# Layer 0's weight units by gathers with row numbers on all cores of a two-layer encoder trunk, with the bias rows stored in two parts

## The diff under test

The first eight units of `qkv` stay plain transfers of SyncE. All units behind them, `qkv`, `o0` and `pq0` included, are now gathered by Pool from one tensor with row numbers, in the order of the ring. The odd cores' row numbers lie past the end for all partitions but 8, so they load a sixteenth of each of these units. The row numbers themselves are loaded first among the constants, with a semaphore of their own. The bias rows no longer have a tile of their own: they lie in `bias1`, and their store is in two parts, maps 0 to 7 and maps 8 to 31, the second held back until slot 32's piece is consumed and the residual's sums are ready. These stores, the four bias loads and the loads of the small tensors behind them move from Pool to SyncE. The scores of the last three heads, what follows them, and O0's last turn and copy come one slot later, and the four multiplications by the query gain stand at successive slots in place of every other one.

```diff
@@ -61,7 +61,7 @@
 TAIL = 2
 
 WEIGHTS = [("qkv", 3 * D // NB), ("o0", D // NB), ("pq0", D // NB), ("kv", 1)]
-QUEUED = ("qkv", "o0", "pq0")
+STAGE0 = ("qkv", "o0", "pq0")
 
 QKV = (("k", 0), ("q", 0), ("q", 1), ("k", 1), ("v", 0), ("q", 2), ("k", 2), ("v", 1), ("q", 3), ("k", 3), ("v", 2), ("v", 3))
 QK_GROUPS = tuple(g for g, (kind, _) in enumerate(QKV) if kind != "v")
...
@@ -73,6 +73,7 @@
 OWN_WEIGHTS = ("bq", "o1", "pq1")
 OWN_UNITS = D * D // (P * UNIT)
 WIDTH = D // COPIES
+QUEUED = 8
 BLOCKS = WIDTH // NB
 PARTS = PH // COPIES
 PART_UNITS = OWN_UNITS // PARTS
...
@@ -116,13 +117,13 @@
 
 O0_SLOT = len(QKV) * PIECES
 U3_SLOT = O0_SLOT + 3 * PIECES
-SCORES = (28, 32, 36, 40, 44, 49, 54, 59, 68, 73, 78, 83, 90, 93, 96, 99)
-WEIGHS = (44, 46, 48, 51, 68, 70, 72, 74, 92, 94, 96, 98, 101, 104, 107, 110)
+SCORES = (28, 32, 36, 40, 44, 49, 54, 59, 68, 73, 78, 83, 90, 94, 97, 100)
+WEIGHS = (44, 46, 48, 51, 68, 70, 72, 74, 92, 94, 96, 98, 101, 105, 108, 111)
 MASK, LEAST, EXPS, COMBINE, TURN, COPY = 2, 4, 5, 6, 7, 10
 OUT, SQUARE = 3, 4
 SUBLN_MEAN, SUBLN_ROOT, SUBLN_SCALE = 5, 6, 7
-O0_TURNS = (60, 83, 106, 118)
-O0_COPIES = (63, 86, 109, 119)
+O0_TURNS = (60, 83, 106, 119)
+O0_COPIES = (63, 86, 109, 120)
 
 
 def at(slots, slot):
...
@@ -151,17 +152,14 @@
     _piece += _n * PIECES
     if _name != "pq0":
         _group += _n
-for _name in QUEUED:
+for _name in STAGE0:
     for _i in range(GROUPS[_name] * PIECES // 2):
         _ring(_name, _i)
 _ring_experts(0)
-FETCHED = (("kv", PIECES // 2), ("bq", OWN_UNITS), ("o1", OWN_UNITS), ("pq1", OWN_UNITS))
-FETCH0 = {}
-for _name, _n in FETCHED:
-    FETCH0[_name] = sum(n for name, n in FETCHED if name in FETCH0)
+BEHIND0 = (("kv", PIECES // 2), ("bq", OWN_UNITS), ("o1", OWN_UNITS), ("pq1", OWN_UNITS))
+for _name, _n in BEHIND0:
     for _i in range(_n):
         _ring(_name, _i)
-FETCHES = sum(n for _, n in FETCHED)
 _ring_experts(1)
 
 
...
@@ -173,9 +171,15 @@
             SPLIT_USED.append(PIECE0[_name] + _n + 1)
 
 
-def by_queue(name):
-
-    return name in QUEUED
+def by_queue(unit):
+
+    return unit < QUEUED
+
+
+FETCH_AT = {}
+for _unit, (_name, _i) in enumerate(RING_ORDER):
+    if not by_queue(_unit) and _name[0] not in "uv":
+        FETCH_AT[_name, _i] = len(FETCH_AT)
 
 
 FIRST_WIDE = RING_AT["u0", 0]
...
@@ -186,7 +190,7 @@
     _place = _unit % RING
     if _unit >= FIRST_WIDE:
         _place = WIDE_ORDER[(_unit - FIRST_WIDE) % WIDE]
-    _at = _place, by_queue(_name)
+    _at = _place, by_queue(_unit)
     _joined = _name[0] == "v" and not lone(int(_name[1]), RING_ORDER[_unit][1])
     _seen[_at] = _seen.get(_at, 0) + (not _joined)
     PLACE.append(_place)
...
@@ -303,7 +309,6 @@
             kT = sb("kT", [P, 4, 2, T], c=c)
             val = sb("val", [P, 2, 2, NB], c=c)
             with ExitStack() as c2:
-                brow_sb = sb("brow_sb", [P, RELS], c=c2)
                 lam = sb("lam", [P, 2, 2, HD], c=c2)
                 rel = sb("rel", [BUCKETS, MAPS], c=c2)
                 buckets = sb("buckets", [BUCKETS, RELS], c=c2)
...
@@ -429,6 +434,10 @@
             n = PLACE[unit]
             at, n = (raw, n) if n < RING else (wide_w, n - RING) if n < RING + SPLITS + 1 else (wide_h, n - RING - SPLITS - 1)
             return at[:, n:n + 2, :].rearrange("p a b -> p (a b)")
+
+        def brow(maps):
+
+            return bias1[maps, 1, :, :].rearrange("p m t -> p (m t)")[:, 0:RELS]
 
         def bias(q):
 
...
@@ -826,6 +835,8 @@
             a.wait_ge(p_turned, n + 1)
             if n >= 4:
                 a.wait_ge(pv_done, n - 3)
+            if n == 5:
+                a.wait_ge(brow_stored, 32)
             if n % 2 == 1:
                 pair = n % 4 // 2
                 nc.scalar.copy(bias1[:, n // 4, 2 * pair:2 * pair + 2, :],
...
@@ -867,8 +878,6 @@
                     turn_hi(a, S_O0, WINDOW_TILE, c)
 
         def least(v, n):
-            if n == 0:
-                v.wait_ge(brow_stored, 16)
             if n % 4 == 0:
                 v.wait_ge(bias_ready, n // 4 + 1)
             v.wait_ge(scored, n + 1)
...
@@ -1321,14 +1330,14 @@
                                          bass.IndirectOffsetOnAxis(ap=peers[layer]["lone"][:, x, y:y + 1], axis=0),
                                          bounds_check=2 * EXPERTS - 1, oob_is_err=False).then_inc(landing(unit), 16)
 
-        def fetch_pool(g, name, n):
-
-            for i in range(n):
+        def fetch_pool(g, name, first, n):
+
+            for i in range(first, n):
                 unit = RING_AT[name, i]
-                at = FETCH0[name] + i
                 wait_free(g, unit)
+                at = FETCH_AT[name, i]
                 g.indirect_dma_start(place(unit), None, d["fetched"], bass.IndirectOffsetOnAxis(ap=fetch[:, at:at + 1], axis=0),
-                                     bounds_check=FETCHES * P - 1, oob_is_err=False).then_inc(landing(unit), 16)
+                                     bounds_check=P * len(FETCH_AT) - 1, oob_is_err=False).then_inc(landing(unit), 16)
 
         def experts_dve(v, layer, mark, marked):
             b = peers[layer]
...
@@ -1402,6 +1411,10 @@
             for g in range(COPIES):
                 eng.dma_start(quarter(d["out"], BLOCKS * g + b), quarter(h_own, b)[half(g)]).then_inc(stored, 16)
 
+        def store_rows(eng, maps):
+            rows = maps.stop - maps.start
+            eng.dma_start(d["brow"][maps], brow(maps).unsqueeze(1).to_broadcast([rows, P // SKEW, RELS])).then_inc(brow_stored, 16)
+
         def own_end(v):
             for b in range(BLOCKS):
                 v.wait_ge(*((v1_half, 1), (v_done, SLOT0[1] + SLOTS[1]))[b])
...
@@ -1422,13 +1435,39 @@
         @block.sync
         def _(sp):
             sp.dma_start(ident[:, :], d["ident"]).then_inc(start_in, 16)
-            for unit, (name, i) in enumerate(RING_ORDER):
+            for unit, (name, i) in enumerate(RING_ORDER[:QUEUED]):
                 if unit < QUARTERS:
                     sp.dma_start(quarter(h, unit), quarter(d["x_window"], unit)).then_inc(x_in[unit], 16)
                     sp.dma_start(quarter(xf, unit), quarter(d["x_far"], unit)).then_inc(far_in[unit], 16)
-                if by_queue(name):
-                    wait_free(sp, unit)
-                    sp.dma_start(place(unit), d[name][i]).then_inc(landing(unit), 16)
+                sp.dma_start(place(unit), d[name][i]).then_inc(landing(unit), 16)
+            sp.wait_ge(brow_ready, 1)
+            store_rows(sp, slice(0, MAPS // KVH))
+            sp.wait_ge(brow_stored, 16)
+            for q in range(KVH):
+                if q == 1:
+                    sp.wait_ge(consumed, SCORES[1])
+                    sp.wait_ge(turned, QUARTERS * S_O0)
+                    sp.wait_ge(sq_ready, QUARTERS * (N_FAR + 1))
+                    store_rows(sp, slice(MAPS // KVH, MAPS))
+                    sp.wait_ge(brow_stored, 32)
+                if q >= 2:
+                    sp.wait_ge(own_bias, 2 * (q - 1))
+                for r in range(SKEW):
+                    src = bass.AP(d["brow"].tensor, q * (MAPS // KVH) * (P // SKEW) * RELS + P - 1 - r,
+                                  [[RELS - SKEW, P // SKEW], [P // SKEW * RELS, MAPS // KVH], [1, T]])
+                    sp.dma_start(bias(q)[r::SKEW], src).then_inc(bias_in[q], 16)
+            sp.wait_ge(bias_ready, KVH)
+            sp.dma_start(subk[:, :, :], d["subk"][0]).then_inc(subk_in, 16)
+            sp.wait_ge(consumed, PIECE0["o0"])
+            sp.dma_start(g_row[:, :], d["g_ffn0"].to_broadcast([P, D])).then_inc(g_in, 16)
+            sp.wait_ge(xg_ready, QUARTERS)
+            sp.wait_ge(s_min, HEADS)
+            sp.wait_ge(own_bias, 2 * KVH)
+            sp.dma_start(copies[:, :], d["copies"]).then_inc(copies_in, 16)
+            for q in range(COPIES):
+                sp.dma_start(g_last[half(q), :], d["g_ffn1"][:, q * WIDTH:(q + 1) * WIDTH].to_broadcast([OWN, WIDTH])).then_inc(g_last_in, 16)
+            sp.wait_ge(psc_done, 4)
+            sp.dma_start(subk[:, :, :], d["subk"][1]).then_inc(subk_in, 16)
             store(sp, 0)
             sp.wait_ge(stored, 16 * COPIES * BLOCKS)
 
...
@@ -1438,48 +1477,23 @@
             g.dma_start(buckets[:, :], d["buckets"]).then_inc(rel_in, 16)
             g.dma_start(rel[:, :], d["rel"]).then_inc(rel_in, 16)
             g.wait_ge(far_in[QUARTERS - 1], 16)
+            g.dma_start(fetch[:, :], d["fetch"]).then_inc(fetch_in, 16)
             g.dma_start(lam[:, :, :, :].rearrange("p a b e -> p (a b e)"), d["lam"].to_broadcast([P, 4 * HD])).then_inc(consts, 16)
             g.dma_start(gsub[:, :], d["subln"].to_broadcast([P, P])).then_inc(consts, 16)
             g.dma_start(sink[:, :, :].rearrange("p k m -> p (k m)"), d["sinks"]).then_inc(consts, 16)
             for to, name in ((gcol, "gcol"), (gf, "gf"), (gkv, "gkv"), (gb, "gb"), (iota, "iota"),
-                             (idle, "idle"), (fetch, "fetch"),
+                             (idle, "idle"),
```

(80 more changed lines are left out.)

## The computation

```python
def diff_attention(h, w_qkv, q_g, k_g, lam, subln_g, w_o, rel_table, layer_idx):
    q, k, v = jnp.split(h @ w_qkv, [qk_w, 2 * qk_w], axis=-1)
    q = rms_norm(q.reshape(B, S, DA_HEADS, 2, DA_HEAD_DIM), q_g) * (DA_HEAD_DIM ** -0.5)
    k = rms_norm(k.reshape(B, S, DA_HEADS, 2, DA_HEAD_DIM), k_g)
    ...
        s = jnp.einsum('bqhmd,bkhmd->bhmqk', qi, k).astype(jnp.float32)
        s = jnp.where(mask, s + bias, -jnp.inf)
        p = jax.nn.softmax(s, axis=-1)
        a = p[:, :, 0] - lam_full * p[:, :, 1]
        return jnp.einsum('bhqk,bkhe->bqhe', a.astype(v.dtype), v)
    ...
    o = rms_norm(o, subln_g) * (1.0 - lam_init)
    return o.reshape(B, S, DA_HEADS * DA_V_DIM) @ w_o

def peer(h, w_query, sub_keys, u, v):
    ...
        q = (xt @ w_query).reshape(PEER_TOKEN_BLOCK, PEER_HEADS, 2, PEER_HALF)
        sc = jnp.einsum('thpd,pnd->thpn', q, sub_keys)
        s_top, i_top = lax.top_k(sc, PEER_TOPK)
        ...
        a = jax.nn.gelu(jnp.einsum('thkd,td->thk', u[experts], xt))
        return jnp.einsum('thk,thkd->td', g * a, v[experts])

def reference(...):
    h = x
    h = h + diff_attention(rms_norm(h, a_norm), ...)
    h = h + peer(rms_norm(h, ffn_norm[0]), ...)
    k_sh, v_sh = shared_kv(h, kv_norm, kv_w, kv_k_norm)
    h = h + sliding_window_attention(rms_norm(h, b_norm), k_sh, v_sh, ...)
    h = h + peer(rms_norm(h, ffn_norm[1]), ...)
```

## The kernel as it stood

| what | us |
|---|---|
| time, median of 3 | 1466.2 (1465.64 to 1466.37) |
| the profiled execution's own time | 1464.43 |
| its span, core 0 | 1462.4 |
| spans of the computing cores 0, 2, 4, 6 | 1462.4, 1462.1, 1460.8, 1461.4 |
| spans of the idle cores 1, 3, 5, 7 | 1448.3, 1455.8, 1450.7, 1450.5 |

### Its profile

One profiled execution on the slowest core, in us unless ns is written; L12 is line 12 of the kernel. 1 busy time (PEld: TensorE's weight loads), 2 busy tenths in 40 slices (PEclk: granted clock), 3 DMA queues, 4 the chain that ended last, 5 costly groups with the idle time before them and its releaser, 6 DMA issues.

```text
span 1462.4 us, 12184 instructions; the slowest of 8 cores (1448.3 to 1462.4 us)
## 1 busy us (share of the span) xinstructions
PE 1155.0 (79%) x3960; PEld 566.8 (39%) x3960; DVE 840.6 (57%) x1536; ACT 423.5 (29%) x905; POOL 326.6 (22%) x306
## 2 busy tenths in 40 slices
PE   7899999999898877777777777778999475655555
PEld 5577777656543323322332232323544211111111
DVE  5667676456796666666645455455223874454545
ACT  6656667246431221221211111112241121111111
POOL 2201010000253212212221212234341253222230
PEclk9999999999999999999999999999999788677778
DMA  9996574379999999999999999999999999999997
GB/s 259 291 332 215 210 250 173 149 257 340 383 429 428 427 427 429 428 427 428 428 429 427 429 427 429 428 428 420 420 421 418 414 403 428 428 430 425 428 428 324
DMA packets 51551, 551.89 MB, mean 377 GB/s; under 512 B 6352, under 2 KB 6592, under 8 KB 9376
## 3 DMA queue, kind: packets, MB, share of 16 engines
q0 software_dynamic: 38352, 464.54, 76.0%
q1 hardware_dynamic: 12976, 86.32, 17.5%
q10 hardware_dynamic: 160, 0.26, 0.1%
HBM read 549.78 MB, written 1.31 MB: 377 GB/s over the span
## 4 chain that ended last, share of the span: by engine, by line
DMA 52%; PE 33%; DVE 6%; issue 5%; ACT 2%; POOL 0%; SPq 0%; POOLq 0%; DVEq 0%; ACTq 0%
DMA wide_w<-in_uv,idx 18%; DMA raw<-in_uv,idx 15%; DMA wide_h<-in_uv,idx 11%; PE ps L525 5%; PE ps L513 5%; PE ps L527 5%; PE ps L526 5%; PE ps L1390 5%; PE ps L1051 3%; DMA raw<-in_qkv 2%; DMA wide_w<-in_uv,lone 2%; DMA wide_h<-in_uv,lone 2%; PE ps L1040 2%; DVE wide_w L1345 1%; PE ps L767 1%
## 5 line engine op out<-in xcount | busy, mean ns | idle before, releaser
L1390 PE MATMUL ps<-raw,diag 128*128 128x512 f32 (+1 forms) x768 | 326.4, 686 | 140.2 <-ACT diag L1368 140.2
L1345 DVE CUSTOM_DVE_ANT_0 raw<-raw,xg 128x2048 f32<-128x2048 f32 x96 | 220.1, 2293 | 162.3 <-DMA raw<-in_uv,idx 162.1
L1372 ACT ACTIVATE ga<-ua,rstd 128x1 f32<-128x1 f32 x192 | 56.5, 294 | 671.3 <-DVE ua L1345 671.2
L1390 PEld LDWEIGHTS ps<-raw,diag 128*128 128x128 f32 (+1 forms) x768 | 114.5, 186 | 350.9 <-ACT diag L1368 221.1
L1390 PE MATMUL ps<-wide_w,diag 128*128 128x512 f32 (+1 forms) x384 | 161.8, 679 | 67.3 <-ACT diag L1368 66.6
L1390 PE MATMUL ps<-wide_h,diag 128*128 128x512 f32 (+1 forms) x384 | 161.9, 666 | 64.5 <-ACT diag L1368 59.9
L467 DVE TENSOR_TENSOR wlo<-raw,whi 128x1024 fp32r<-128x1024 f32 x122 | 148.3, 1222 | 87.0 <-ACT whi L460 85.6
L1313 POOL DMA_INDIRECT raw<-in_uv,idx x96 | 115.2, 1200 | 367.8 <-DVE ua L1345 177.1
L1345 DVE CUSTOM_DVE_ANT_0 wide_w<-wide_w,xg 128x2048 f32<-128x2048 f32 x48 | 110.0, 2292 | 81.5 <-DMA wide_w<-in_uv,idx 81.5
L1345 DVE CUSTOM_DVE_ANT_0 wide_h<-wide_h,xg 128x2048 f32<-128x2048 f32 x48 | 110.0, 2292 | 79.6 <-DMA wide_h<-in_uv,idx 79.6
L460 ACT ACTIVATE whi<-raw 128x1024 fp32r<-128x1024 f32 x122 | 127.5, 1057 | 85.8 <-PE ps L527 73.3
(11 more groups left out here) (263 smaller groups left out, 1071.5 us busy)
## 6 DMA issues: line engine op xcount, KB each, us to landing
raw<-in_qkv SPq DMA_DIRECT2D x48, 1024.0 KB, 15.3
raw<-in_o SPq DMA_DIRECT2D x16, 1024.0 KB, 4.9
raw<-in_pq SPq DMA_DIRECT2D x16, 1024.0 KB, 11.2
bias_sb<-bias_rows POOLq DMA_DIRECT2D x32, 128.0 KB, 10.3
raw<-in_uv,idx POOLq DMA_INDIRECT x96, 31.2
h<-in_x_window SPq DMA_DIRECT2D x4, 256.0 KB, 10.1
xf<-in_x_far SPq DMA_DIRECT2D x4, 256.0 KB, 11.0
g_row<-in_g_ffn POOLq DMA_DIRECT2D x1, 1024.0 KB, 4.9
```

Source lines behind the costliest of these rows:

```text
L1345: nc.vector.tensor_tensor_reduce(out=rows, in0=rows, in1=xg[:, :], scale=1.0, scalar=0.0, op0=ALU.mult, op1=ALU.add, accum_out=b["ua"][:, ...
L1372: nc.scalar.activation(b["ga"][:, k:k + 1], b["ua"][:, k:k + 1], ACT.Gelu_apprx_tanh, scale=rstd[:, norm:norm + 1]).then_inc(gelu_done, 1)
L1390: last = nc.tensor.matmul(to, peers[layer]["diag"][:, k % DIAGS, 0:width], place(unit)[:, q * NB:(q + 1) * NB], start=(k == 0), stop=(k == ...
```

## Measured

The kernel needs nearly the same time, 0.45% less.

| | kernel before | changed kernel |
|---|---|---|
| time, median | 1466.3 us | 1460.2 us |
| time, lowest and highest | 1464.6 to 1473.0 | 1459.9 to 1460.9 |
| span of the slowest core | 1462.4 (core 0) | 1457.8 (core 4) |
| first expert gather of cores 0, 2, 4, 6 | 374.12, 371.00, 371.40, 372.84 | 367.46, 368.59, 368.29, 367.20 |
| first scores of cores 0, 2, 4, 6 | 82.6, 81.2, 81.6, 81.3 | 79.5, 80.7, 80.4, 79.3 |

The changed kernel is faster by 0.45%: ratio 0.9955, 95% interval 0.9942 to 0.9967. Its runs also lie closer together, within about 1 us, where those of the kernel before spread over more than 8. The two profiled executions, from which spans and rows come, took 1464.43 and 1459.87 us, 4.6 us apart where the medians are 6.1 apart.

The account below looks back on a forecast made before the run. The prediction took layer 0's projection loads, slowed by contention between cores, as the bound. It reckoned 7.3 us from starving less 1.3 (late first gather, last turn) = 6 us, 1466.2 - 6 = 1460.2 us, range 1455.5 to 1465.5.

Parts of the forecast that it names:

- Place and direction: Layer 0's projections, 40 to 80 us: contention between cores starves weight loads; pacing odd cores removes it and the gain stays.
- The rate: Computing cores' loads in layer 0's projections: about 428 GB/s once the first eight units are in, near 38 us.
- What starving costs: Core 0's TensorE, 40 to 80 us: 73 and 71 matmuls against 88 next window, 32 short, 7.3 us.
- The moved slots: Heads moved by one slot: together with the bias rows' move to SyncE, 0 to 1 us of loss.
- The sum: Whole kernel: 7.3 us from starving less 1.3 (late first gather, last turn) = 6 us, giving 1460.2 us.
- Pool: Pool issuing gathers: first near 35 us, about 1.2 us each against 2.45 us per unit, so Pool keeps up.
- The bias rows: Bias rows leave Pool for SyncE: together with the heads' move by one slot, 0 to 1 us of loss.
- The way to 1469 us: Late gathers of units 9 to 12 and O0's last turn eat the gain and 3 us more; slower had 0.08.

## Review

### Why the forecast time came out, and which of its terms did not

**The main cause.** The odd cores' loads no longer compete with those of the computing cores while the units of `qkv` behind the eighth and the bias rows come in. With the gathers but the old slots the kernel took 1462.6 us against 1469.2 before on the same chip. When the odd cores were let read in full all through layer 0's projections, the otherwise changed kernel took 1473.3 us there; when only from 110 us on, 1460.6 against 1459.4 on another chip. So the relief up to about 110 us carries the gain, and without it the rest of the change loses: 1473.3 us is 4.1 above the kernel before, with bias rows for which VectorE waited 11 us. The last heads' slots add 1.0 to 2.6 us per core. The kernel before with nothing changed but its odd cores' reading was not run.

**Place and direction: right.** The prediction said that weights bound the kernel from 40 to 80 us through contention, that pacing would remove it, and that what is gained there reaches the end. Core 0 went from 273 to 376 GB/s from 40 to 60 us, its odd neighbour from 276 to 82; ScalarE's wait of 11.3 us for weights went away. With all odd cores reading in full in the changed kernel core 0 had 302 GB/s there, so 74 of the 103 GB/s gained are the odd cores' and 29 the rest of the change. From the first expert gather to the end of the span core 0 took 1088.3 us before and 1089.4 after, core 2 1091.1 and 1089.1: both are transfers, at 427 to 429 GB/s in most slices, and an earlier start is an earlier end to within 2 us. The Trainium skill, "HBM Reference", section "Specifications (TRN2)", says that two cores share a memory domain, that one streaming alone has about 425 GB/s, and each of two about 358. The trace agrees on the first figure (427 to 429). It comes near the second where all eight cores of the kernel before read little but weights: 331 to 357 GB/s from 340 to 360 us. Here is core 0, with the DMA share and the GB/s at the end:

```profile
340.00:360.00 20.00, 20.00 (x75) 12.17 (x74) 9.97 (x24) 10.64 (x23) 0.00 (x0) 1.00 1.01 350
```

From 40 to 80 us, beside the bias rows, it was 273 to 304, less than the page's share; there the measurement decides.

**The rate: too high.** The prediction gave the computing cores about 428 GB/s once the first eight units are in. They had 376 to 404 from 40 to 60 us and 349 to 365 from 60 to 80, at a DMA share of 1.01 to 1.03, beside the bias rows. It was enough: no even core waited for a weight.

**What starving costs: mis-sized.** The prediction took 73 and 71 matmuls against 88 in the next window and made 7.3 us of it. That yardstick was wrong. The even cores of the changed kernel, which wait for no weight, do 153 to 157 matmuls from 40 to 80 us, not 176, since sixteen longer ones fall there (592 ns in the mean against about 390 to 440), and TensorE still waits 2.0 us for the split weights: core 2 had 76 and 80 before as well as after. Core 0 was short of 13, not 32, and its first scores came 3.1 us earlier (82.6 to 79.5). On cores 2, 4 and 6 it was 0.5, 1.2 and 2.0, but part of that is another start: counted from the first weight matmul, the way to the first scores fell from 68.5 to 65.1 us on core 0 and from 66.8 to 64.8 on core 4, from 66.0 to 65.1 on core 6, and on core 2 it did not fall (64.8 and 65.5). In other runs it is more: in a run of the kernel before with other slots only, one core had its first scores at 89.5 us, about 9 late. Since the slowest of four cores counts, the median may well lose more than one trace shows; the profiled execution of the kernel before, 1464.4 us, was faster than every one of its timed runs beside the changed kernel.

**The moved slots: wrong sign.** The prediction gave them, with the bias rows, 0 to 1 us of loss. They gained. In the kernel before a score waited 2.0 us for VectorE near 278 us; on two of four computing cores the granted clock was then 0.66 in the mean of the 5 us from 280 us on, and four matmuls took 3.46 us in place of 1.88. With the last three heads one slot later the wait was 0.6 us and in the changed kernel no computing core's clock fell there (1.00 from 280 to 285 us). With old and new slots in the changed kernel the way from the first scores to the first expert gather was 290.5 (288.9 where the clock held) and 287.9 us: 2.6 or 1.0 us. In the time it did not show by itself: the kernel before with only the slots moved took 1469.7 us against 1469.2 (ratio 0.9967 to 1.0007), as starved cores hid it. The Trainium skill, "TensorE: Matmul & The Clock Gate", Part 1, says that the throttled clock is the default and that activity lifts it; the trace agrees on cores 0 and 6, where the fall came behind idle time and the granted clock was 1.00 in all other 20 us stretches up to 380 us. On cores 2 and 4 the same wait of 2.0 us left it at 1.00, so not every such wait brings the fall.

**The sum.** 7.3 less 1.3 gave 6; the trace of core 0 has 3.1 up to the first scores and 3.5 behind them, 6.7 us at the first expert gather. Of the 3.5, 2.6 are the slots; about 1 us is left, which the loads or the query gains at successive slots brought, and no run told these apart. Two errors of opposite sign, 4.2 us too much for starving and a loss where there was a gain of 3.5, thus made a time that fits: that forecast and median both say 1460.2 us is luck. The range held the time; the reckoning in it did not hold.

**Pool: right.** The row numbers went out at 25.51 us (23 was said) and the clearing of `kT` ended at 33.2 (31 was said), yet the first gather followed at 33.34 us on core 4 (35 was said). A gather took Pool 1.15 us in the mean (1.2 was said), and from 43 us on gathers waited for free places. The way to 1469 us that the prediction named, by gathers that land late, did not come: ScalarE waited for no weight.

**The bias rows: missed.** The prediction saw in them a change of engine. They are the second deadline in the same stretch: the first mask is in VectorE's order ahead of the weights' rest halves. With all rows stored at once in the changed kernel the mask waited 6.3 to 7.4 us and the time was 1465.9 us, 3.3 us more than with the old slots on the same chip and some 6 more than the changed kernel on the other occasions. As it is, the mask still waits up to 1.7 us for the loads (1.7, 0, 1.1 and 0.3 on cores 0, 2, 4, 6).

### What to carry to other kernels

Where cores that compute nothing still load, ask in which stretch the others want for supply, and pace them there; the rest brings little (1.2 us or nothing here from 110 us on). A shortage falls on every deadline of the stretch: when one stream is served better, look for the small transfer that comes last, and for what stands behind it in the same engine's stream. Judge a core's loss against a core that is well fed in the same stretch, not against the next stretch, whose work is other.

### What the runs showed that was not expected

Behind a wait of 2.0 us of TensorE two computing cores lost another 1.7 us and the other two nothing, by the clock that fell (granted 0.66 over 5 us) or held. Taking 2.0 us of that wait away gave 2.6 and 1.0 us.

And the scatter of the kernel before, 1466.0 to 1477.5 us on one chip, was no noise of the chip alone. On that chip the gathers with the old slots stayed within 1460.5 to 1463.5 us. On another the changed kernel stayed within 1458.9 to 1460.8 beside 1465.1 to 1471.9 of the kernel before. The traces point at the first 90 us: with the old loads an even core took 64.8 to 74.3 us from its first weight matmul to its first scores, with the gathers and paced odd cores 64.4 to 65.8.
